# Two down-projection chunks per expert requested from ScalarE's DMA queue instead of SyncE's

**Profiler page.** One profiled execution on the slowest core, in us unless ns is written; L12 is line 12 of the kernel. 1 busy time (PEld: TensorE's weight loads), 2 busy tenths in 40 slices (PEclk: granted clock), 3 DMA queues, 4 the chain that ended last, 5 costly groups with the idle time before them and its releaser, 6 DMA issues.

```text
span 1641.1 us, 33364 instructions
## 1 busy us (share of the span) xinstructions
PE 1609.4 (98%) x13823; PEld 763.5 (47%) x13823; DVE 608.9 (37%) x1193; ACT 302.8 (18%) x618; POOL 203.1 (12%) x266
## 2 busy tenths in 40 slices
PE   9999999999999899999999999999999999999996
PEld 7677487786746333333333333333333333333332
DVE  4359549404324423332333223332333323332334
ACT  2310120017212121112111121111111121112113
POOL 3624300015000000000000000000000000000000
PEclk9999999999998899999999999999999999999998
DMA  7556646622353599999999999999999999999992
GB/s 237 150 173 215 227 156 218 206 64 97 148 232 138 212 396 390 403 390 401 398 396 387 401 398 391 398 387 398 399 391 389 394 403 391 402 387 402 396 355 106
DMA packets 70402, 509.73 MB, mean 311 GB/s; under 512 B 11295, under 2 KB 11743, under 8 KB 45119
## 3 DMA queue, kind: packets, MB, share of 16 engines
q1 hardware_dynamic: 60070, 485.28, 74.8%
q0 software_dynamic: 10272, 23.67, 6.0%
HBM read 491.61 MB, written 21.98 MB: 313 GB/s over the span
## 4 chain that ended last, share of the span: by engine, by line
PE 96%; DVE 1%; issue 1%; ACT 1%; DMA 1%; POOL 0%; SPq 0%; POOLq 0%; DVEq 0%; ACTq 0%
PE PS L1248 41%; PE PS L866 16%; PE PS L1255 14%; PE PS L1261 7%; PE PS L1174 3%; PE PS L917 2%; PE PS L982 2%; PE PS L1236 1%; PE PS L1281 1%; PE PS L1292 1%; PE PS L968 1%; PE PS L1104 1%; PE PS L1031 1%; PE PS L1076 1%; PE PS L1090 1%
## 5 line engine op out<-in xcount | busy, mean ns | idle before, releaser
L1248 PE MATMUL PS<-weight_ring,region_experts 128*32 128x512 f32 x6144 | 680.2, 594 | 2.7 <-issue 1.5
L1248 PEld LDWEIGHTS PS<-weight_ring,region_experts 128*32 128x32 f32 x6144 | 200.8, 110 | 413.3 <-issue 410.9
L1255 PE MATMUL PS<-weight_ring,act_turned 128*32 128x512 f32 x2048 | 232.2, 594 | 0.0
L866 PE MATMUL PS<-region_x,region_w 128*128 128x260 f32 (+1 forms) x928 | 209.4, 385 | 0.9 <-DVE region_x L1462 0.9
L866 PEld LDWEIGHTS PS<-region_x,region_w 128*128 128x128 f32 x928 | 175.2, 190 | 31.8 <-issue 3.4
L1595 DVE TENSOR_TENSOR region_experts<-region_experts,region_x 128x640 bf16<-128x640 f32 x33 | 27.2, 825 | 406.8 <-DMA region_experts<-b_gu 406.4
L1255 PEld LDWEIGHTS PS<-weight_ring,act_turned 128*32 128x32 f32 x2048 | 63.3, 110 | 137.7 <-issue 134.0
L1261 PE MATMUL PS<-weight_ring,act_turned 128*32 128x256 f32 x2048 | 122.2, 379 | 0.0
L622 POOL DMA_INDIRECT y_acc<-region_x,idx_i x31 | 44.9, 1448 | 621.2 <-issue 621.2
L1261 PEld LDWEIGHTS PS<-weight_ring,act_turned 128*32 128x32 f32 x2048 | 66.6, 110 | 71.2 <-issue 38.3
L606 POOL DMA_INDIRECT region_x<-h_rows,idx_i x33 | 33.8, 1024 | 431.5 <-DVE idx_i L1612 352.3
(11 more groups left out here) (278 smaller groups left out, 1296.4 us busy)
## 6 DMA issues: line engine op xcount, KB each, us to landing
weight_ring<-w_gu SPq DMA_DIRECT2D x128, 2048.0 KB, 11.8
weight_ring<-w_down SPq DMA_DIRECT2D x64, 2048.0 KB, 16.7
region_w<-w_mt SPq DMA_DIRECT2D x33, 512.0 KB, 4.3
weight_ring<-cache_kT SPq DMA_DIRECT2D x64, 256.0 KB, 4.0
weight_ring<-cache_v SPq DMA_DIRECT2D x64, 256.0 KB, 4.1
weight_ring<-w_out SPq DMA_DIRECT2D x2, 2048.0 KB, 10.3
weight_ring<-bias_strip SPq DMA_DIRECT2D x1, 2560.0 KB, 13.2
region_x<-xT SPq DMA_DIRECT2D x4, 536.0 KB, 6.7
```

The costliest lines, as they stand in the source:

```text
L866: mm = pe.matmul(PB[j % 2][:, a, 0:width], lhs(k), rhs(k)[:, width * a:width * a + width], start=(k == 0), stop=(k == nk - 1))
L1248: mm = pe.matmul(out[GRP * j:GRP * j + GRP], hTe[:, k, GRP * g:GRP * g + GRP], weights(c)[:, k, :], start=(k == 0), stop=(k == KD - 1))
L1255: pe.matmul(bank(3)[GRP * j:GRP * j + GRP], actT[:, k, GRP * g:GRP * g + GRP], w_dn[:, k, 512 * q:512 * q + 512], start=(k == 0), stop=(k ...
```

**Old kernel.**

| what | value |
|---|---|
| time, median of 3 runs | 1644.01 us (1643.29 to 1644.07) |
| the profiled execution: time, span | 1642.89 us, 1641.1 us |
| TensorE busy, share of the span | 1609.4 us, 98% |
| granted TensorE clock, mean | 0.987 |
| hardware queue: bytes, share of 16 engines | 485.28 MB, 74.8% |
| software queue (gather, scatter-add) | 23.67 MB, 6.0% |
| gate and up chunk, request to landing, 1200 to 1236 us | 13.0 us |
| down chunk, request to landing, 1200 to 1236 us | 17.4 us |
| scatter-add, request to landing, 1200 to 1236 us | 11.0 us |
| gather, request to landing, 1200 to 1236 us | 10.5 us |

**Computes.**

```python
def expert_block(args):
    xe, e = args
    gu = xe @ w_gu[e] + b_gu[e]                      # 1024 x 2048 per expert
    gate = jnp.minimum(gu[:, :D_EXPERT], SWIGLU_LIMIT)
    up = jnp.clip(gu[:, D_EXPERT:], -SWIGLU_LIMIT, SWIGLU_LIMIT)
    act = (up + 1.0) * gate * jax.nn.sigmoid(SWIGLU_ALPHA * gate)
    return act @ w_down[e] + b_down[e]               # 1024 x 1024 per expert
...
y = jnp.zeros((N + 1, D_MODEL), jnp.float32).at[slot_tok].add(yb.astype(jnp.float32) * slot_gate[:, None])[:N]
```

**Change tried.** ScalarE asks for the down chunks of the next expert on its own DMA queue: chunk 4 after it has copied the last turned activations, chunk 5 after its wait on an earlier scatter-add, ahead of its copies of the result. SP asks for them only in the further passes (`first` false), which run when an expert has over 96 rows.

```diff
--- before.py
+++ after.py
@@ SyncE, experts
                     sp.wait_ge(S["b_wide_done"], b * NE + e)
                     bias_load(e)
-                    for c in range(2):
-                        sp.wait_ge(S["down_done"], (b * NE + e - 1) * 2 + c + 1)
-                        ring_load(4 + c, e)
+                    if not first:
+                        for c in range(2):
+                            sp.wait_ge(S["down_done"], (b * NE + e - 1) * 2 + c + 1)
+                            ring_load(4 + c, e)
@@ ScalarE
+            def down_load(c, e):
+
+                act.wait_ge(S["down_done"], (e - 1) * 2 + c + 1)
+                act.dma_start(W6[:, slot(4 + c):slot(5 + c)], w_down[bass.ds(e, 1), c].rearrange("a p x -> (a p) x")).then_inc(r_full[4 + c], 16)
+
             def pair(b, i, first=False, last=False):
...
                     act.wait_ge(S["turned"], ne * 2 + 2)
                     act.activation(actT[:, 4:8, 0:64], tA[:, :, 0:64], ACT.Copy).then_inc(S["actT_ready"], 1)
+                    if first and not (last and u == 1):
+                        down_load(0, e + 1)
                     hTe_out(b * SELS + e + 2)
...
                     act.wait_ge(scat[u], (b * (NE // 2) + i + (1 if u == 0 or first else 0)) * 16)
+                    if first:
+                        down_load(1, e + 1)
                     act.wait_ge(S["down_done"], ne * 2 + 2)
                     act.activation(ysc[u][0:CAP, 0:512], bank(3)[0:CAP], ACT.Copy)
```

**Outcome.** The kernel now needs 0.88% more time.

| kernel | median | runs | ratio to before, 95% interval |
|---|---|---|---|
| before | 1644.28 us (1642.06 to 1645.26) | 13 | |
| changed | 1659.0 us (1649.45 to 1666.6) | 13 | 1.0088 [1.0074, 1.0103] |

The change costs 14.7 us, 0.9%. It also spreads the times: the kernel before stays within 3.2 us, the changed one within 17.2 us. Its profiled execution is the fastest of its 13 (1649.45 us, span 1647.5 us), so this profile shows less than half of the loss; the profile of a slower execution follows with the experiments.

A forecast was written before the change was run, and what follows sets the result against it. The prediction took TensorE to bound the expert stage, with the DMA engines also full. It summed 1644 us before, 5 us for draining the backlog and about 25 us for the scatter-add to 1674 us, range 1643 to 1705 us.

The forecast's parts named there:

- The DMA engines have no room in the expert stage, so order counts: Expert stage: DMA engines show a share of 1.00 at 392 GB/s, so transfers have no room and their order counts.
- TensorE is the bound: Expert stage: TensorE is busy 99.54 of 100 us at the full granted clock, and the change removes nothing from it.
- The two queues share evenly, so urgent loads lose what slack ones gain: Expert loads: with even sharing, each 2 MB down chunk takes up to about 5.3 us from urgent chunks.
- The bias rows have 0.6 us to spare ahead of the pick, and draining the backlog costs 5 us once: Before TensorE's pick: bias rows have 0.6 us to spare; draining the backlog to the new order costs perhaps 5 us once.
- The scatter-add takes 3 to 4 us more, 0.7 to 1.5 us of new wait per expert, 22 to 46 us in all: Scatter-add of 11.0 us beside two large streams: 3 to 4 us more, 2.5 us to spare, 22 to 46 us over 31 experts.
- ScalarE's requests meet no deadline: ScalarE's order: its two DMA issues, 0.33 us each on SP, meet no tight deadline.
- The other side: nothing stalls, 1642 us: Rival, expert stage: uneven sharing, or TensorE loses its 0.46 us idle per 100; 1642 us. Chances: faster 0.06, within 0.2% 0.24.
- The sum, 1674 us: Whole kernel: 1644 + 5 + about 25 = 1674 us, range 1643 to 1705 us; chance of slower 0.70.

**Why the prediction had the direction and not the size.**

**Main cause.** The changed kernel is 14.7 us slower mainly since the bias rows (24 KB per expert), the last thing in SyncE's queue, come too late. They and the last gate and up chunk, chunk 3, share the DMA engines evenly with a down chunk that nobody needs for another 20 us (47.4% and 52.7% of the engines in one stretch). VectorE's compare of slot numbers for the next expert waits for the bias rows. The pick, TensorE's short product with the compare's result, waits for the compare. With the bias rows asked for ahead of chunks 1 and 3 and nothing else altered, the time fell from 1662.67 to 1642.46 us, where the kernel before ran in 1644.2 us. (The same move in the kernel before was worth 3.8 us, so 16.4 of those 20.2 us are harm undone. The 1662.67 us are of four executions; with the 1659.0 us of 13 in their place it is 12.7 of 16.5 us.) With only the first down chunk on ScalarE's queue, the one that runs beside chunk 3 and the bias rows, the kernel took 1657.13 us, 12.8 us over before.

**The DMA engines have no room in the expert stage, so order counts.** Right, and it qualifies the other half of that step, that TensorE is the bound. The kernel before showed a DMA share of 1.00 at 392 GB/s, and in 20 of its last 23 experts TensorE began the first round of gate and up within 0.1 us of the landing of its chunk: 33.56 us per expert in the mean, where its work alone takes 33.38. With the down chunks asked for only once the bias rows had landed, so that the engines ran about half empty for some 4 us per expert, the kernel took 1692.42 us.

**The two queues share evenly, so urgent loads lose what slack ones gain.** Right: 437 GB/s in SyncE's queue alone became 202 there and 232 in ScalarE's, 23 and 25 us after the pick. The Trainium skill states it in "DMA: Bandwidth & Descriptors", section "Queues, rings and completion order": each DMA engine goes round between the queues it has work for. The trace agrees: 47.4% and 52.7% of the engines for the two.

**The bias rows have 0.6 us to spare ahead of the pick, and draining the backlog costs 5 us once.** Right as the place, wrong as the price. I took it as settled once the backlog had drained into the new order. It comes back in every expert, as the even sharing does: 26 of 30 compares ended within 0.5 us of the pick. In the profile of an execution of 1664.68 us TensorE stood 11.8 us for them by the row of waits, and the whole loss of its expert loop, 27.5 us above 31 times 33.38 us (5.7 in the kernel before), lies around the pick: 13.8 us between an expert's first round and its pick, 13.9 us between the pick and the transposes that follow it.

**The scatter-add takes 3 to 4 us more, 0.7 to 1.5 us of new wait per expert, 22 to 46 us in all.** This is the step that failed: a mis-sized term. (3 to 4 us less the 2.5 us to spare is 0.5 to 1.5 us, and the 25 us of the sum stand near the low end.) The scatter-add went from 11.0 to 11.8 us at the median, not to 14 or 15. It was also asked for 0.5 us later behind TensorE's down product, as ScalarE now puts a request ahead of its copies of the result:

```profile
y_acc<-region_x,idx_i POOLq DMA_INDIRECT x31, 11.8
```

```profile
ACT region_x L826 <- PE PS L1271: 157.4, 31, 5.1
```

(the changed kernel, 560 to 1600 us, the view of DMA issues and the view of waits; before it was 11.0 us, and 141.9 us over the same 31 copies.) The product of gate and up, which waits for the scatter-add, kept about 1 us ahead of TensorE's transposes, which wait for the product, and TensorE waited 0.3 to 1.0 us for it in all. With only the second down chunk on ScalarE's queue, where that wait stands alone, the kernel took 1650.37 us, 6.0 us over before. I counted on the scatter-add meeting two full streams all the time. But the gate and up stream is nearly empty in that part of the loop: in the changed kernel SyncE's queue carried 0 to 16 GB/s in the first four microseconds after the pick, when ScalarE's carried 252 to 435. The scatter-add, asked for 3.4 us ahead of the pick, met a second large stream only in its last four of twelve microseconds.

**ScalarE's requests meet no deadline.** Nearly right: the kernel with the bias rows early has the same requests and took 1642.46 us. The 0.5 us by which they push the scatter-add is the one effect that the traces show, and it is part of the small one above.

**The other side: nothing stalls, 1642 us.** The relief was real, and smaller than the harm. The kernel before lost about 5 us over its 31 experts ahead of the first rounds, waiting for a gate and up chunk, and the changed kernel lost nothing there.

**The sum, 1674 us.** It came out 15 us too high: 25 us for the scatter-add where 6 us is its cost alone, and 5 us for the bias rows, where their early request took back 20.2 us. The direction was right, with the weight on the wrong one of two waits that were both named. That owes something to luck: the term that carried the forecast stands for a wait of 0.3 to 1.0 us in the changed kernel.

**What to carry to other kernels.**

Here, where the engines were full, a second DMA queue added no bandwidth. It gave each queue half, and so moved priority from the urgent to what stood alone in the new queue. "DMA: Bandwidth & Descriptors" of the Trainium skill says, under "Issuing engines are not separate DMA queues", that requests from several engines save only the time to make them; the rates here agree (393 GB/s before, 392 after, over the expert stage). Look for the small transfer at the end of a queue that an engine waits for: a wait of 13 us on 24 KB is the sign to look how soon after it another engine is held up (the kernel before had the same wait, and its bias rows were still 0.6 us early). Asking for it early cost nothing in either kernel here. And in a stage that fills the DMA engines, a request held back until something else has landed is not made up for: it cost 48 us over 31 experts here.

**What else the runs showed of the hardware.**

Waits of about 2 us by TensorE at the pick were followed by half clock. In the slower profile of the changed kernel (1664.68 us) TensorE had stood 1.98 us before its pick at 996.50; the granted clock then was 0.50 (the 1.2 GHz level of 1.2 and 2.4) for 3.4 us, and again after the wait of 2.03 us before the pick at 1375.65:

```profile
997.50:1000.70 3.20, 3.20 (x20) 1.04 (x16) 1.81 (x3) 0.63 (x1) 0.00 (x0) 0.50 1.01 357
1376.30:1379.60 3.30, 3.30 (x17) 0.85 (x20) 2.15 (x3) 0.63 (x1) 0.00 (x0) 0.50 1.01 356
```

(windows; the third column from the right is the clock.) Each cost 1.7 us: pick to transposes took 14.49 and 14.44 us there, and 12.8 us in nearly all other experts whose pick had waited. With only the first down chunk on ScalarE's queue it happened once, after a wait of 1.71 us, again with 14.49 us; after the other waits for the compare, the longest 1.43 us, the clock stayed at 1.00. The wait alone doesn't decide it. With both down chunks asked for only after the bias rows, TensorE stood 1.9 to 2.5 us eleven times ahead of a first round or a down product, and the clock stayed at 1.00 through all of the expert loop; what makes the difference is left open. So a late transfer of 24 KB costs its own lateness and now and then a slow stretch on top; the profile at 1649.45 us has none of these in its loop.

Whether the spread of the changed kernel's times comes from how often that happens was not settled, as only two of its executions have a profile here. The clock can't be much of the loss itself: the mean granted clock over the span is 0.984 to 0.989 in the 13 executions of the changed kernel and 0.985 to 0.989 in 19 of the kernel before.
